# Scores over past keys: fp32 queries held in the array, fp32 keys streamed, in place of an fp16 split of the keys

**Profiler page.** The page is one execution under the profiler, slowest core; times in us unless marked ns, Lnnn a source line. Parts: engine busy times, 40 slices in busy tenths (PEclk is TensorE's granted clock), DMA queues, the critical chain, the costliest instruction groups (busy, mean ns, idle before and its releaser), DMA issues. The chain is left out here.

```text
span 2672.3 us, 64653 instructions
## 1 busy us (share of the span) xinstructions
PE 2283.5 (85%) x26373; PEld 1774.1 (66%) x26373; DVE 1439.1 (54%) x2313; ACT 873.1 (33%) x1577; POOL 346.0 (13%) x555
## 2 busy tenths in 40 slices
PE   6898888787977997779999979998777777999998
PEld 3566777766744884657777757664666655777776
DVE  2446777675573447575433365557666656544233
ACT  2335443442231222333322231146333323333222
POOL 1003233332000000101100000014111110111000
PEclk8889888888986996889999989999788888999999
DMA  7323899997356000213333324451999931332331
GB/s 247 103 85 129 291 349 324 347 340 265 88 186 217 4 3 5 78 54 89 87 86 89 88 67 138 134 174 41 266 298 276 280 111 41 87 86 84 91 88 60
DMA packets 308578, 392.58 MB, mean 147 GB/s; under 512 B 25616, under 2 KB 226650, under 8 KB 308308
## 3 DMA queue, kind: packets, MB, share of 16 engines
q1 hardware_dynamic: 276580, 282.15, 34.6%
q0 software_dynamic: 31728, 106.59, 12.4%
HBM read 377.98 MB, written 10.70 MB: 145 GB/s over the span
## 5 line engine op out<-in xcount | busy, mean ns | idle before, releaser
L820 PE MATMUL bank<-yT,WH 128*128 128x288 f16 x3200 | 534.4, 291 | 46.1 <-DVE yT L674 34.6
L820 PEld LDWEIGHTS bank<-yT,WH 128*128 128x128 f16 x3200 | 315.1, 99 | 145.5 <-issue 48.3
L884 DVE SCALAR_TENSOR_TENSOR WL<-wring,WH 128x1024 f16<-128x1024 f32 x194 | 255.3, 1320 | 259.9 <-ACT WH L864 259.8
L1370 DVE TENSOR_TENSOR KL<-bank,KH 128x512 f16<-128x512 f32 x416 | 283.3, 688 | 192.1 <-ACT KH L1346 184.2
L1346 ACT CAST KH<-bank 128x512 f16<-128x512 f32 x416 | 242.6, 586 | 380.4 <-PE bank L1264 380.1
L820 PE MATMUL bank<-uT,WH 128*128 128x288 f16 x2048 | 338.0, 288 | 10.7 <-DVE WL L884 10.7
L820 PE MATMUL bank<-yT,WL 128*128 128x288 f16 x1600 | 332.3, 290 | 0.0
L864 ACT ACTIVATE WH<-wring 128x1024 f16<-128x1024 f32 x194 | 203.5, 1054 | 267.0 <-PE bank L820 220.9
L820 PEld LDWEIGHTS bank<-uT,WH 128*128 128x128 f16 x2048 | 201.5, 98 | 63.3 <-DVE WL L884 11.3
L820 PE MATMUL bank<-uT,WL 128*128 128x288 f16 x1024 | 210.9, 288 | 0.0
L820 PE MATMUL bank<-hT,WH 128*128 128x288 f16 x960 | 162.3, 293 | 32.1 <-DVE hT L711 21.4
(11 more groups left out here) (452 smaller groups left out, 3946.5 us busy)
## 6 DMA issues: line engine op xcount, KB each, us to landing
wring<-in_ada_w SPq DMA_DIRECT2D x96, 512.0 KB, 4.7
vslot<-in_cache_fox_v POOLq DMA_DIRECT2D x182, 256.0 KB, 5.4
vTd<-in_state_dil_k SPq DMA_DIRECT2D x80, 512.0 KB, 12.3
vslot<-in_state_dil_v POOLq DMA_DIRECT2D x78, 512.0 KB, 12.7
yT<-in_cache_fox_k SPq DMA_DIRECT2D x128, 256.0 KB, 5.5
krows<-in_cache_fox_k SPq DMA_DIRECT2D x128, 256.0 KB, 5.2
wring<-in_mlp_up SPq DMA_DIRECT2D x64, 512.0 KB, 4.0
wring<-in_mlp_down SPq DMA_DIRECT2D x64, 512.0 KB, 3.9
```

What stands on the lines that cost most here:

```text
L820: last = nc.tensor.matmul(bank[b + h][:, 0:HALF], w[s % 2][:, c, :], x[:, s % parts * KC + c, h * HALF:(h + 1) * HALF], start=(s % parts = ...
L884: nc.vector.scalar_tensor_tensor(WL[s % 2][:, :, :], w[:, :, :], WSCALE, WH[s % 2][:, :, :], ALU.mult, ALU.subtract).then_inc(w_free, 1)
L1370: nc.vector.tensor_tensor(KL[i][:, :], turned[n % NT][:, :], KH[i][:, :], ALU.subtract).then_inc(lo_out, 1)
```

**Starting point.**

- median of 3 runs: 2687.7 us (2677.56 to 2688.43)
- profiled execution, span: 2672.3 us
- busy share PE / PEld / DVE / ACT / POOL: 85% / 66% / 54% / 33% / 13%
- mean granted TensorE clock: 0.901
- first to last turn of past keys, even layer: 247.1 to 628.8 us
- first to last turn of past keys, odd layer: 1857.5 to 2146.5 us
- ACT cast L1346, DVE subtract L1370, mean of one: 586 ns, 688 ns

**Reference program.**

```python
pk, pv = _gather_pages(cache_fox_k, page_table), _gather_pages(cache_fox_v, page_table)
s = einsum('bqhd,bkhd->bhqk', q, k).astype(f32) * ATTN_SCALE
s = s + cq - cum_k                  # forget bias, one number a key and head
pr = softmax(s, axis=-1)
y = einsum('bhqk,bkhd->bqhd', pr, v)
# odd layer: the same over idx = q_idx - d * arange(span + 1), for three (window, dilation) pairs
```

**Modification.** The split of the turned keys into two fp16 tiles goes. The turned block is copied once, in fp32, three units in four by ScalarE and one in four by VectorE. The queries become the stationary operand (32 columns, zero outside a unit's own eight-column strips), the fp32 keys stream past them, and four products a unit run in four column strips of the array; an even and an odd unit accumulate into one block of 128 rows. Scores therefore come out as rows of queries: ScalarE copies a group of four units to SBUF and TensorE turns the two blocks back, after which VectorE adds the bias in two halves. The turned keys have two PSUM banks in place of three, the softmax steps and the values come one slot later, and the query tile is built without the fp16 parts but with more columns. The loads of `rw_w2`, `rw_a2` and `rw_g2` move from the head of the program to the RWKV stage.

```diff
     def attend_past(nt, E, TU, KR, VR, LEAD, chunk0, Q, KNEW, VNEW, load_k, load_v, bias_of, new_bias_of, K_home, k_in, V_home=(), v_first=(), LANDED=16):
-        QB, QH, QL = Q
...
-        turned = [bank[i] for i in (0, 1, 6)]
+        BACK = LAG + 1
+        turned = [bank[0], bank[1]]
...
+        backed = bank[6]
...
-            KH = [sb(sc, f"KH{i}", [P, 512], F16) for i in range(NB)]
-            KL = [sb(sc, f"KL{i}", [P, 512], F16) for i in range(NB)]
+            KT = [sb(sc, f"KT{i}", [P, 512]) for i in range(NB)]
+            SQ = [sb(sc, f"SQ{i}", [P, 256]) for i in range(2)]
...
+            by_dve = lambda n: n % NB == 1
+            def wait_copied(eng, n):
+                if by_dve(n):
+                    eng.wait_ge(kt_d, n // NB + 1)
+                else:
+                    eng.wait_ge(kt_a, n // NB * (NB - 1) + max(n % NB, 1))
...
-                            pe.wait_ge(lo_out, n - NT + 1)
+                            wait_copied(pe, n - NT)
...
                     def products(n):
-                        v, i, g = n // nu * E + n % E, n % NB, n // SG
-                        pe.wait_ge(lo_out, n + 1)
+                        i, g, pair, even = n % NB, n // SG, n % SG // 2, n % 2 == 0
+                        wait_copied(pe, n)
...
-                            pe.wait_ge(sc_out, g - 1)
+                            pe.wait_ge(sq_out, g - 1)
                         for j in range(4):
-                            o = scored[g % 2][:, (n % SG) * 64 + 16 * j:(n % SG) * 64 + 16 * j + 16]
-                            jc = slice(j * P, (j + 1) * P)
-                            nc.tensor.matmul(o, KH[i][:, jc], QH[:, v, j, :], start=True, stop=False)
-                            nc.tensor.matmul(o, KH[i][:, jc], QL[:, v, j, :], start=False, stop=False)
-                            last = nc.tensor.matmul(o, KL[i][:, jc], QH[:, v, j, :], start=False, stop=True)
+                            last = nc.tensor.matmul(scored[g % 2][32 * j:32 * j + 32, pair * P:(pair + 1) * P], Q[:, n // nu * 2 + n % 2, j, :],
+                                                    KT[i][:, j * P:(j + 1) * P], start=even, stop=not even, tile_position=(0, 32 * j),
+                                                    skip_group_check=True)
...
+                    def turn_back(g):
+                        pe.wait_ge(sq_out, g + 1)
+                        if g:
+                            pe.wait_ge(sc_out, 2 * g)
+                        for pair in range(2):
+                            cols = slice(pair * P, (pair + 1) * P)
+                            last = nc.tensor.transpose(backed[:, cols], SQ[g % 2][:, cols], ident)
+                        last.then_inc(bk_ok, 1)
...
                         for e in range(E):
                             for j in range(4):
-                                last = nc.tensor.matmul(bank[4][0:NDEC, 64 * e + 16 * j:64 * e + 16 * j + 16], KNEW[:, j + 4 * e, :],
-                                                        QB[:, s * E + e, j, :], start=True, stop=True)
+                                last = nc.tensor.matmul(bank[4][0:NDEC, 64 * e + 16 * j:64 * e + 16 * j + 16].rearrange("p (h q) -> p h q", h=2),
+                                                        KNEW[:, j + 4 * e, :], Q[:, s * 2 + e, j, :].rearrange("p (h b q) -> p h b q", h=2, b=2)[:, :, e, :],
+                                                        start=True, stop=True)
...
+                        n = i - BACK
+                        if 0 <= n < N and n % SG == SG - 1:
+                            turn_back(n // SG)
...
                 def _(act):
-                    def high(n):
+                    def take_turned(n):
...
-                        nc.scalar.copy(KH[i][:, :], turned[n % NT][:, :]).then_inc(hi_out, 1)
+                        nc.scalar.copy(KT[i][:, :], turned[n % NT][:, :]).then_inc(kt_a, 1)
+                    def take_scores(g):
+                        act.wait_ge(sc_ok, (g + 1) * SG)
+                        if g >= 2:
+                            act.wait_ge(bk_ok, g - 1)
+                        nc.scalar.copy(SQ[g % 2][:, :], scored[g % 2][:, 0:256]).then_inc(sq_out, 1)
...
                     for i in range(slots):
-                        if i < N:
-                            high(i)
-                        s, r = divmod(i - LAG - nu, nu)
+                        if i < N and not by_dve(i):
+                            take_turned(i)
+                        n = i - LAG
+                        if 0 <= n < N and n % SG == SG - 1:
+                            take_scores(n // SG)
+                        s, r = divmod(i - BACK - nu, nu)
...
                 def _(dve):
-                    def low(n):
+                    def take_turned(n):
...
-                        dve.wait_ge(hi_out, n + 1)
-                        nc.vector.tensor_tensor(KL[i][:, :], turned[n % NT][:, :], KH[i][:, :], ALU.subtract).then_inc(lo_out, 1)
+                        dve.wait_ge(kt_ok, n + 1)
+                        if n >= NB:
+                            dve.wait_ge(sc_ok, n - NB + 1)
+                        nc.vector.tensor_copy(KT[i][:, :], turned[n % NT][:, :]).then_inc(kt_d, 1)
...
-                        dve.wait_ge(sc_ok, (g + 1) * SG)
+                        dve.wait_ge(bk_ok, g + 1)
...
-                        view = lambda x: x.rearrange("p (t h q) -> p t h q", t=SG // E, q=8)
-                        nc.vector.tensor_tensor(view(ST[s % 2][:, u0:u0 + SG, :].rearrange("p t c -> p (t c)")), view(scored[g % 2][:, 0:64 * SG]),
-                                                bias_of(s, u0 // E, SG // E), ALU.add).then_inc(sc_out, 1)
+                        for b in range(2):
+                            nc.vector.tensor_tensor(ST[s % 2][:, u0 + b:u0 + SG:2, :].rearrange("p a (h q) -> p a h q", q=8),
+                                                    backed[:, 0:256].rearrange("p (a h b q) -> p a h b q", a=2, b=2, q=8)[:, :, :, b, :],
+                                                    bias_of(s, u0, b), ALU.add).then_inc(sc_out, 1)
...
-                            dve.wait_ge(sc_out, g + 1)
+                            dve.wait_ge(sc_out, 2 * g + 2)
...
                     for o in mixed:
...
                     for i in range(slots + 1):
-                        if i < N:
-                            low(i)
-                        n = i - LAG
+                        if i < N and by_dve(i):
+                            take_turned(i)
+                        n = i - BACK
...
-                        s, r = divmod(i - LAG - nu, nu)
+                        s, r = divmod(i - BACK - nu, nu)
...
     def query_steps(Q, src, halves):
-        dst, high, rest = Q
-        zero, qb_ok = sem("zero"), sem("qb_ok")
+        zero, q_ok = sem("zero"), sem("q_ok")
         def on_dve(dve):
-            n = 0
-            nc.vector.memset(dst[:, :, :, :], 0.0).then_inc(zero, 1)
+            nc.vector.memset(Q[:, :, :, :], 0.0).then_inc(zero, 1)
...
-            for half in range(halves):
+            for b in range(2):
                 for j in range(4):
                     for hp in range(2):
...
-                        n += 1
-                        nc.vector.tensor_scalar(dst[r, half::halves, j, 8 * hp:8 * hp + 8], dec(src[r, 4 * half + j, NPR:TOK]), SCALE, None,
-                                                ALU.mult).then_inc(qb_ok, 1)
-            dve.wait_ge(qb_ok, n)
-            nc.vector.tensor_copy(high[:, :, :, :], dst[:, :, :, :]).then_inc(qb_ok, 1)
-            dve.wait_ge(qb_ok, n + 1)
-            nc.vector.tensor_tensor(rest[:, :, :, :], dst[:, :, :, :], high[:, :, :, :], ALU.subtract).then_inc(qb_ok, 1)
-            dve.wait_ge(qb_ok, n + 2)
+                        at = 16 * hp + 8 * b
+                        nc.vector.tensor_scalar(Q[r, b::2, j, at:at + 8], dec(src[r, (4 * b if halves == 2 else 0) + j, NPR:TOK]), SCALE, None,
+                                                ALU.mult).then_inc(q_ok, 1)
+            dve.wait_ge(q_ok, 16)
...
     def fox(decay):
...
-            def bias_of(vs, t0, n):
-                v = decay[:, vs, :, t0:t0 + n].rearrange("p h t -> p t h")
-                return v.unsqueeze(3).to_broadcast([P, n, 8, 8])
-            attend_past(PAGES // 2, 1, 2, 4, 8, 2, 4, (QB, QH, QL), KNEW, VNEW, load_k, load_v, bias_of,
+            def bias_of(vs, u0, b):
+                return decay[:, vs, :, u0 + b:u0 + 4:2].rearrange("p h a -> p a h").unsqueeze(3).to_broadcast([P, 2, 8, 8])
+            attend_past(PAGES // 2, 1, 2, 4, 8, 3, 4, Q, KNEW, VNEW, load_k, load_v, bias_of,
...
+            lora = sb(sc, "lora", [P, DA])
+            g2 = sb(sc, "g2", [P, DA])
+            lora_in = sem("lora_in")
...
+                sp.dma_start(lora[0:64, :], I["rw_w2"][0]).then_inc(lora_in, 16)
+                sp.dma_start(lora[64:128, :], I["rw_a2"][0]).then_inc(lora_in, 16)
+                sp.dma_start(g2[:, :], I["rw_g2"][0]).then_inc(lora_in, 16)
...
```

(22 more changed lines are left out.)

**Effect.** Faster: a run takes 0.71% less time than it did.

The changed kernel takes 2668.65 us, the median of four runs (2663.48 to 2669.29), against 2683.76 us for the kernel before in four runs (2677.56 to 2688.43). The ratio is 0.9929, with a 95% interval of 0.9912 to 0.9947: by the ratio 19 us faster, from 14 to 24. The two medians themselves differ by 15.1 us.

A forecast was written before the change was run, and what follows sets the result against it. The prediction took transfers, more than TensorE, to set the pace where the change acts. Gains of 26 us (even layer) and 2 us (odd), less 4 us of costs, net 24 us: 2664 us, 2640 to 2692 us 8 times in 10.

The forecast's parts named there:

- the one that the forecast named: Even layer: the change takes VectorE's subtraction away for three units in four; TensorE had waited 39.5 us for it.
- two thirds of it, 26 us: Even layer: engines' gain, bounded by 39.5 us of waits; some dips stay because values wait for the sequence's maximum.
- TensorE's work moves little: Per unit: products go from about 0.31 us to 0.2 us, and turning back adds some 0.08 us.
- the new products save 8 us: TensorE's work: about 0.03 us saved on each of 256 units, 8 us, off the path while transfers are late.
- The forecast's reason: Where the change acts, transfers set the pace more than TensorE; the even layer's DMA share is 0.93 at 330 GB/s.
- the odd layer 2 us: Odd layer: DMA share 1.03 at 279 GB/s, so freeing an engine cannot shorten that stretch; a gain of 2 us.
- 4 us for the tails and the larger query tile: Cost term: two longer tails and the larger query tile together add 4 us.
- The rival: Sequence changes: they cause the dips; extra copy and turn lengthen each of 16 by 1.5 us, 2710 us; chance slower 0.08.
- The 343 GB/s: Even layer: streaming 256 units of 512 KB, 134 MB, takes 390 us at this rate and 331 us at 406 GB/s.

**Why the prediction came true, and which terms were off.**

The forecast was 2664 us, 24 us faster. The change measured 2668.65 us, 19 us faster by the ratio of 0.9929 (0.9912 to 0.9947), and 23.0 us faster in a second comparison of six runs.

The main cause is the one that the forecast named: VectorE no longer subtracts for each turned key block, so TensorE waits less at its queue. In the even layer VectorE spent 174.2 us on 256 subtractions of 689 ns; after the change it spends 44.2 us on 64 copies of 691 ns:

```profile
L1399 DVE COPY KT<-bank 128x512 f32<-128x512 f32 x64 | 44.2, 691 | 117.9 <-PE bank L1271 117.9
```

It is shown by the kernel before with the subtraction alone cut from 512 to 128 columns, which took 2659.51 us against 2686.05 us, 26.5 us faster, with TensorE's products untouched. That is as much as the whole gain of the change. The forecast took the 39.5 us of TensorE's waits for the subtraction as the most that the engines could give, and two thirds of it, 26 us, as their gain. This term was too large: the change's turns in the even layer shortened by 14.3 us in one profile (381.7 to 367.4) and 19.6 us in another (362.1).

The forecast said that TensorE's work moves little and that the new products save 8 us. This step failed. Four fp32 products in column strips were priced by the value products, 0.05 us each, but each group stands between turns that use the whole array, and the way into the strips and back was put at nothing. The weight loads show 0.17 us idle on the way into the strips and 0.20 us on the way out, at every unit without another wait: 0.37 us a unit, more than the 0.31 us that all twelve fp16 products had taken. From one turn to the next TensorE took 0.78 us before and 0.94 us after, and for four units with their values 4.2 us before and 5.1 us after. Over 256 units this is an estimated 58 us more, where the forecast had 8 us less. The Trainium skill says in "TensorEngine Tiling (Array Packing)", under Key Properties, that changing the tiling mode drains TensorE; this trace agrees, with those 0.17 and 0.20 us.

The stage did not grow by it. TensorE had time to spare in its waits, and it was granted the higher clock for longer: from 300 to 580 us its busy time rose from 227.3 to 256.5 us, at a clock of 0.99 in place of 0.89. The forecast's reason, that the path is held by late transfers, was half right. With half of the bytes loaded, the kernel before still took 360.9 us for its turns in place of 381.7, so the engines' waits held it nearly as long. The changed kernel with half the bytes took 347.6 us in place of 367.4, with TensorE 96% busy and 0.3 us of waits for keys: after the change TensorE's own time is close behind the transfers. So relief of TensorE alone showed little in the even layer. With TensorE's work regrouped, so that it switches four times for four units in place of ten, its busy time fell from 256.5 to 225.9 us, and in the same 280 us waits of 25.8 us for VectorE's copies came in, and 26.8 us for keys in place of 12.3 us. That kernel took 2658.64 us against 2663.22 us for the change, not a difference that these runs can tell.

The forecast gave the odd layer 2 us, because with a DMA share of 1.03 nothing that frees an engine could shorten it. The gain did not come: the turns went from 289.2 to 290.1 us in one profile and to 295.8 us in another. But the reason does not hold as it was put: with TensorE's work regrouped the same turns took 281.7 us in one profile, at a DMA share of 1.03 again. The forecast charged 4 us for the tails and the larger query tile; the stretches behind the last turns grew by 3.2 and 1.0 us.

The rival was that the slow stretches come from the change of sequence itself, and that the longer way to the maximum costs 1.5 us sixteen times with nothing gained, for 2710 us. In part this did happen. At each of the seven changes of sequence in the even layer TensorE now waits for the copy of the scores, which stands behind the exponent on ScalarE: 13.1 us in all, 1.9 us each. The odd layer shows no such wait. The rival failed because the wait for the subtraction that went with the split was three times as long, 39.5 us.

Part of the hit is luck, then: the engines' gain was set too high and TensorE's extra time at nothing. The 343 GB/s at which the forecast streamed the even layer stands in none of its rows; the profile has 341 GB/s from 300 to 580 us. The terms as measured in the two stages add up to a gain of 9 us in one profile and 11 us in the other, against 19 to 23 us by the times. The rest is not located, since the only profile of the kernel before is of a quick execution.

Two more things stay open. One is whether the change, with its 19 to 23 us, is behind the 26.5 us of the short subtraction because of the switches: the intervals overlap (0.9912 to 0.9947 and 0.988 to 0.9924). The other is how much of the change's gain the higher granted clock gave; no run separates it. The short subtraction needed little of it, with 0.91.

**What to carry to other kernels.**

An instruction on an engine that looks half idle can cost the kernel time when it stands in that engine's queue behind longer work and another engine waits for its result; look for the wait, not for the busy share, and shorten that one instruction to see what it is worth. When a product moves to column strips, price the way into the strips and back as well as the product, and count how often the program goes back and forth. Before calling a stage bound by transfers, load half the bytes and see how much of its time stays. And when a copy moves to another engine, look for what already stands in that engine's queue.

**What the runs showed of the hardware.**

An fp32 product with 32 stationary columns shows as two instructions, 2,048 for the even layer's 1,024 products, where an fp32 turn shows as one, 1,024 for 1,024. Switching between column strips and the whole array left the weight loads idle for 0.17 to 0.21 us, in every group of the stretch shown. A DMA share of 1.02 to 1.03 came with 278 GB/s in the odd layer of the changed kernel and with 288 GB/s in that of the regrouped one, so a share of 1 was no fixed rate. And from 300 to 580 us of the even layer the granted clock, a mix of the levels of 1.2 and 2.4 GHz, was 0.89 before, with TensorE busy for 227.3 us, and 0.99 after, with 256.5 us; in the regrouped kernel, with 225.9 us, it was 0.93.
